# Feed-forward weight sums: the first sum of each unit moved from VectorE to an adding DMA sent from GpSimd

### What is the reference?

```
def _swiglu(x, w_gu, w_down):
    gu = x @ w_gu
    return (jax.nn.silu(gu[..., :D_FF]) * gu[..., D_FF:]) @ w_down

# in each of the two layers:  x is 512 x 1024, D_FF = 2816
h = _rms(x) * (1.0 + sc2) + sh2
x = x + g2 * _swiglu(h, ffn_w_gu[i], ffn_w_down[i])
```

### Which lines change?

S1 is no longer made by VectorE from the ring. GpSimd sends two DMAs for each unit: the first copies A21 from HBM into the buffer of S1, the second, sent when the first has landed, adds A22 from HBM to it. S1 has two buffers by turns (units 0 and 1 use the first, from unit 2 on they alternate), each a quarter of the raw h, whose rows of 256 float32 stand 2 KB apart; S4, which had two, has one. The waits follow: the sums S2 and the rounding of S1 wait for the adding DMA, S3 for the ring blocks, and S4 for the S4 product of the unit before.

```diff
-        self.summed, self.joined = Step(chip, "seven_summed", 4 * n), Step(chip, "seven_joined", 2 * n)
+        self.summed, self.joined = Step(chip, "seven_summed", 3 * n), Step(chip, "seven_joined", 2 * n)
+        self.loaded = Step(chip, "seven_loaded", 16 * n, chip.tally("seven_loaded"))
+        self.added = Step(chip, "seven_added", 16 * n, chip.tally("seven_added"))
...
+    def first_sum(self, d):
+
+        return (d - 1) % 2 if d >= 2 else 0
...
-    def sum1(self, dve, d, freed=None):
-        self.c.wait_block(dve, self.blocks[d])
-        self.c.wait_block(dve, self.blocks[d] + 1)
-        if d:
-            self.wait_done(dve, d - 1, self.S1)
+    def sum1(self, pool, d, freed=None):
+        if d == 1 or d >= 3:
+            self.wait_done(pool, max(d - 2, 0), self.S1)
         if freed:
-            freed(dve)
-        a21, a22 = (self.in_ring(self.c.ring, self.blocks[d] + 1, n) for n in range(2))
-        dve.tensor_tensor(self.s1[0], a21, a22, ALU.add).then_inc(self.summed.sem, 1)
+            freed(pool)
+        s1, half = self.s1[self.first_sum(d)][0], SLOT // 2
+        a21, a22 = (self.c.io["stream"][self.blocks[d] + 1, :, n * half:(n + 1) * half] for n in range(2))
+        source = [a.rearrange("p (k n) -> p k n", k=self.QUARTER) for a in (a21, a22)]
+        pool.dma_start(s1, source[0]).then_inc(self.loaded.sem, 16)
+        pool.wait_ge(self.loaded.sem, self.loaded.of(16 * d + 15))
+        pool.dma_start(s1, source[1], accum_op=ALU.add).then_inc(self.added.sem, 16)
+
+    def wait_sum1(self, eng, d):
+        eng.wait_ge(self.added.sem, self.added.of(16 * d + 15))
 
     def sum2(self, dve, d, freed=None):
...
-        dve.wait_ge(self.summed.sem, self.summed.of(4 * d))
-        dve.tensor_tensor(self.s2[0], self.s1[0], self.place(d, self.A11, 0), ALU.subtract)\
+        self.c.wait_block(dve, self.blocks[d])
+        self.wait_sum1(dve, d)
+        dve.tensor_tensor(self.s2[0], self.place(d, self.S1, 0), self.place(d, self.A11, 0), ALU.subtract)\
            .then_inc(self.summed.sem, 1)
 
     def sum4(self, dve, d, freed=None):
-        if d >= 2:
-            self.wait_done(dve, d - 2, self.S4)
+        if d:
+            self.wait_done(dve, d - 1, self.S4)
...
@@ def ffn, vector
         forms.make(dve, 0)
-        seven.sum1(dve, 0, lambda eng: forms.wait_made(eng, 0))
         forms.make(dve, 1)
         first_product(0)
         seven.sum2(dve, 0, lambda eng: forms.wait_made(eng, 1))
...
-                seven.sum1(dve, n)
                 seven.sum2(dve, n)
                 seven.sum3(dve, n)
...
-                seven.sum4(dve, n, forms.wait_last if n == 1 else None)
+                seven.sum4(dve, n)
...
-            seven.sum1(dve, n)
             evict(p, 5)
...
     def gpsimd(pool):
+        seven.sum1(pool, 0, lambda eng: forms.wait_made(eng, 0))
+        seven.sum1(pool, 1)
+        seven.sum1(pool, 2, forms.wait_last)
+        for d in range(3, len(units)):
+            seven.sum1(pool, d)
         tail.gpsimd(pool)
```

More of the change, by code:

```diff
@@ L2450, in place @@
             return self.in_ring(ring, x + 1, i == self.A22)
-        return {self.S1: self.s1, self.S2: self.s2, self.S4: self.s4[d % 2]}[i][low]
+        return {self.S1: self.s1[self.first_sum(d)], self.S2: self.s2, self.S4: self.s4}[i][low]
+    def first_sum(self, d):
+        return (d - 1) % 2 if d >= 2 else 0
     def high_place(self, d, i):
@@ L2496, in sum3 @@
         a21 = self.place(d, self.S3, 0)
+        self.c.wait_block(dve, self.blocks[d])
+        self.c.wait_block(dve, self.blocks[d] + 1)
         dve.tensor_tensor(a21, a21, self.place(d, self.A11, 0), ALU.subtract).then_inc(self.summed.sem, 1)
     def sum4(self, dve, d, freed=None):
-        if d >= 2:
-            self.wait_done(dve, d - 2, self.S4)
+        if d:
+            self.wait_done(dve, d - 1, self.S4)
         if freed:
             freed(dve)
-        dve.wait_ge(self.summed.sem, self.summed.of(4 * d + 1))
-        dve.tensor_tensor(self.s4[d % 2][0], self.place(d, self.A12, 0), self.s2[0], ALU.subtract)\
+        dve.wait_ge(self.summed.sem, self.summed.of(3 * d))
+        dve.tensor_tensor(self.s4[0], self.place(d, self.A12, 0), self.s2[0], ALU.subtract)\
            .then_inc(self.summed.sem, 1)
     def low(self, dve, d, i):
-        dve.wait_ge(self.summed.sem, self.summed.of(4 * d + (2 if i in (self.A11, self.S1) else 3)))
+        dve.wait_ge(self.summed.sem, self.summed.of(3 * d + (1 if i in (self.A11, self.S1) else 2)))
         dve.wait_ge(self.rounded.sem, self.rounded.of(7 * d + i))
@@ L2518, in high @@
             self.c.wait_block(act, self.blocks[d] + 1)
-        else:
-            n = {self.S1: 0, self.S2: 1, self.S3: 2, self.S4: 3}[i]
-            act.wait_ge(self.summed.sem, self.summed.of(4 * d + n))
+        elif i == self.S1:
+            self.wait_sum1(act, d)
+        else:
+            n = {self.S2: 0, self.S3: 1, self.S4: 2}[i]
+            act.wait_ge(self.summed.sem, self.summed.of(3 * d + n))
         if i < self.S3 and self.behind[d] is not None:
@@ L2712, in ffn @@
         behind[d] = downs[p - 1][0] + 2 if p else b0
-    seven = Seven(chip, units, behind, FF_LOWER, scratch(0, 1), scratch(1, 1), (scratch(0, 0), scratch(1, 0)), extra,
+    seven = Seven(chip, units, behind, FF_LOWER, (scratch(0, 1), scratch(1, 0)), scratch(1, 1), scratch(0, 0), extra,
                   forms.moving(), banks)
```

### Where does the old version spend its time?

How to read it: one execution, slowest core, us unless ns; L and a number is a source line. 1 busy time by engine, 2 the same in 40 slices (tenths; PEclk the granted TensorE clock), 3 DMA queues, 4 the chain that set the end, 5 groups by cost and what they waited for, 6 DMA issues and landing times.

```text
span 2514.1 us, 37753 instructions
## 1 busy us (share of the span) xinstructions
PE 2441.0 (97%) x15762; PEld 2030.6 (81%) x15762; DVE 1594.8 (63%) x2225; ACT 1084.2 (43%) x1621; POOL 542.5 (22%) x190
## 2 busy tenths in 40 slices
PE   8998989999999999999999999999999999999999
PEld 7747875798989878789898878999877877777776
DVE  5678767796868775388666653666417526666505
ACT  5653544352524435444343432333334335444523
POOL 0412103100000244520000033323132433111132
PEclk7999999999999999999999999999999999999999
DMA  7122344235354343124323322212222222111121
GB/s 288 67 92 76 74 106 176 87 110 192 118 176 160 126 166 111 51 84 157 112 101 101 118 105 92 77 68 84 76 84 99 90 84 101 67 51 68 59 90 61
DMA packets 94409, 264.26 MB, mean 105 GB/s; under 512 B 55200, under 2 KB 55840, under 8 KB 69280
## 3 DMA queue, kind: packets, MB, share of 16 engines
q1 hardware_dynamic: 91936, 253.46, 29.2%
q10 hardware_dynamic: 2304, 8.39, 0.9%
HBM read 256.05 MB, written 5.78 MB: 104 GB/s over the span
## 4 chain that ended last, share of the span: by engine, by line
PE 78%; DVE 12%; ACT 3%; issue 3%; DMA 2%; POOL 1%; SPq 0%; DVEq 0%; ACTq 0%; POOLq 0%
PE bank L356 14%; PE bank L358 14%; PE bank L357 14%; PE bank L2561 5%; PE bank L2563 5%; PE bank L2564 5%; PE bank L289 2%; PE bank L287 2%; PE bank L288 2%; DVE q_rope L4629 1%; PE bank L4093 1%; PE bank L4406 1%; PE bank L915 1%; PE bank L265 1%; PE bank L266 1%
## 5 line engine op out<-in xcount | busy, mean ns | idle before, releaser
L387 POOL TENSOR_TENSOR ring_low<-ring,w_high 128x2048 fp32r<-128x2048 f32 (+1 forms) x102 | 466.4, 4573 | 1729.4 <-ACT w_high L377 1729.4
L377 ACT ACTIVATE w_high<-ring 128x2048 fp32r<-128x2048 f32 (+1 forms) x134 | 247.0, 1849 | 268.3 <-PE bank L358 256.6
L356 PE MATMUL bank<-h_high,w_high 128*128 128x512 f32 (+1 forms) x584 | 234.9, 402 | 0.2 <-DVEq L3934 0.2
L358 PE MATMUL bank<-h_high,ring_low 128*128 128x512 f32 (+1 forms) x584 | 232.4, 398 | 0.0
L357 PE MATMUL bank<-h_low,w_high 128*128 128x512 f32 (+1 forms) x584 | 230.9, 395 | 0.0
L356 PE MATMUL bank<-z_high,w_high 128*128 128x512 f32 x380 | 151.4, 398 | 5.1 <-DVE z_low L4587 1.5
L358 PE MATMUL bank<-z_high,ring_low 128*128 128x512 f32 x380 | 150.5, 396 | 0.0
L357 PE MATMUL bank<-z_low,w_high 128*128 128x512 f32 x380 | 149.9, 395 | 0.0
L356 PE MATMUL bank<-hidden_high,w_high 128*128 128x512 f32 x352 | 139.5, 396 | 0.0
L358 PE MATMUL bank<-hidden_high,ring_low 128*128 128x512 f32 x352 | 139.5, 396 | 0.0
L357 PE MATMUL bank<-hidden_low,w_high 128*128 128x512 f32 x352 | 138.6, 394 | 0.0
(11 more groups left out here) (559 smaller groups left out, 6556.6 us busy)
## 6 DMA issues: line engine op xcount, KB each, us to landing
ring<-in_stream SPq DMA_DIRECT2D x186, 1024.0 KB, 4.8
ada_slot<-in_ada_next SPq DMA_DIRECT2D x40, 512.0 KB, 4.1
ada_slot<-in_gains SPq DMA_DIRECT2D x17, 512.0 KB, 4.0
ada_slot<-in_first SPq DMA_DIRECT2D x16, 512.0 KB, 4.5
scale_weights<-in_first SPq DMA_DIRECT2D x4, 1024.0 KB, 22.9
inverse<-scratch_inverse SPq DMA_DIRECT2D x32, 128.0 KB, 3.3
x_res<-in_x SPq DMA_DIRECT2D x2, 1024.0 KB, 8.5
w_first<-in_first SPq DMA_DIRECT2D x2, 1024.0 KB, 12.5
```

The source lines that it names most:

```text
L356: pe.matmul(out, w_high[:, k, cols], x_high, start=start, stop=False)
L358: return pe.matmul(out, w_low[:, k, cols], x_high, start=False, stop=stop)
L377: act.activation(self.high_buf[:, b % 2, 0:cols], self.c.ring[:, b % SLOTS, 0:cols], ACT.Copy)\
L387: pool.tensor_tensor(self.c.ring_low[:, b % SLOTS, 0:cols], self.c.ring[:, b % SLOTS, 0:cols], self.high_buf[:, b % 2, 0:cols].bitcast(F32 ...
```

### How long did it take before?

| | |
|---|---|
| time, median of 3 | 2511.23 us |
| span of the profiled execution | 2514.1 us |
| PE busy | 2441.0 us (97%) |
| DVE (VectorE) busy | 1594.8 us (63%) |
| ACT (ScalarE) busy | 1084.2 us (43%) |
| POOL (GpSimd) busy | 542.5 us (22%) |
| DMA, mean | 105 GB/s |
| first sum, DVE line 2484 | 20 instructions, median 1221 ns |

### Did it help?

The kernel now needs 0.98% more time.

The changed kernel takes 2537.55 us (median of 4, 2537.21 to 2538.33) against 2511.28 us; the ratio is 1.0098, 95% interval 1.0084 to 1.0113. It is 26.3 us slower, outside the predicted range of 2512 to 2534 us.

A forecast was written before the change was run, and what follows sets the result against it. The prediction took TensorE to set the pace in the units. From 2511.2 us it added 9.2 for idle TensorE at both feed-forward starts and took off 0.4, giving 2520 us, range 2512 to 2534 us.

The forecast's parts named there:

- a late S1 at the start of each feed-forward: Unit 0's S1 lands about 516.6 us, VectorE stands 6.4 us at S2, TensorE idles 4.6 us; both feed-forwards 9.2 us.
- TensorE sets the pace, and relieving VectorE gives back under 1 us: In the units, TensorE is busy 19.80 and 19.67 of 19.80 us; taking 24 us off VectorE returns under 1 us.
- The added traffic fits: In the units, the 1 MB per unit that the DMAs add should fit.
- The single S4 buffer can be afforded: In each unit VectorE waits some 2 us for an S4 product, affordable with the sum gone.
- A slack of 1.8 us between VectorE's rest of S2 and TensorE: At unit 0, the rest of S2 ends at 523.44 us and TensorE wants it at 525.26 us.
- The pair of DMAs takes 10 us: At unit 0, two 512 KB transfers of 4.0 us, plus 2 us estimated for sending from GpSimd and adding.
- Later units do not wait: From unit 2 S1 is fetched over a unit ahead; unit 1's comes about when the late VectorE asks for it.
- The rival that came near: At each feed-forward's start, adding much slower than copying costs 10 us more per start, 2540 us; no chance of its own.

The follow-up runs named there:

- the kernel with unit 0's copy alone: Against the kernel with only unit 0's first sum by DMA, unit 0's adding DMA is left out, so S1 is A21 alone: 2514.46 us.

### Why was the prediction wrong?

The kernel became slower for the reason that was forecast, a late S1 at the start of each feed-forward, but by 26.3 us where 9 were forecast; the time lies above the range.

**Main cause.** S1 of units 0 and 1 comes from two DMAs in a row and lands after VectorE asks for it; VectorE works in program order, so TensorE goes without operands behind it. Units 0 to 2 of the two feed-forwards together took 143.1 us instead of 120.6. With VectorE making S1 of units 0 and 1 again and 16 of the 20 DMA pairs kept, the kernel took 2514.8 us, where the change has 2537.6 and the kernel before 2511.3. With the DMA pairs kept for unit 0 alone it took 2533.3 us.

**TensorE sets the pace, and relieving VectorE gives back under 1 us: right.** In the groups of units behind the first one, where no S1 is late, the times are the same to 0.1 us. At the start the freed 1.2 us only became a longer wait for ScalarE's gate (1.46 us, 0.23 before).

**The added traffic fits: right but for a few us.** The kernel with 16 of 20 pairs was 1.0012 (1.0001 to 1.0022) of before, 2.9 us.

**The single S4 buffer can be afforded: right.** The forecast had VectorE wait some 2 us in a unit for it; in the changed kernel it waited 1.0 us in 12 of the 20 units. With all sums by VectorE and only the buffers changed the kernel took 2510.7 us, ratio 0.9995 (0.9984 to 1.0005).

**A slack of 1.8 us between VectorE's rest of S2 and TensorE: right.** Measured from the first of the two matmuls that set the bits of the banks just ahead of unit 0, VectorE's S2 began 9.4 and 7.0 us later than before in the two feed-forwards, and TensorE's product with it 7.5 and 5.3 us later (13.66 and 11.46 us behind those matmuls, 6.12 before). The slack took 1.9 and 1.6 us.

**The pair of DMAs takes 10 us: mis-sized.** The 10 us were two plain transfers of 4.0 us and 2 us for sending and adding that no row gave. For unit 0 the pair took 12.3 and 10.4 us from the first send to S2. The adding DMA landed after 6.0 us in both; the copy took 5.8 us in the first feed-forward and 4.0 in the second. A block of the ring moved beside the copy in both, but more of it in the first (0.84 MB against 0.43 MB until the addition was sent), which is the likely reason and was not isolated. VectorE stood 9.06 and 7.09 us, not 6.4, and TensorE's start on S2 was late by 12.9 us in all instead of 9.2. TensorE's idle time at unit 0 was 4.4 and 4.9 us, close to the forecast 4.6, but in the first that is luck: another 3.2 us of the lateness passed with TensorE busy, nearly all of it at the low clock.

The Trainium skill, "DMA: Bandwidth & Descriptors", section on the anatomy of one DMA from GpSimd, gives 2.0 us plus the bytes at 436 GB/s; my estimate from it is 3.2 us for 512 KB. Here the copies landed after 3.7 us at best (median 4.1), and the adding DMAs after 5.5 at best (median 8.6), so both lie above that estimate. From send to landing (min/median/max), copies and then adding DMAs of the changed kernel:

```profile
DMA to landing us min/median/max: 3.7/4.1/8.5
```
```profile
DMA to landing us min/median/max: 5.5/8.6/10.3
```

**Later units do not wait: this step failed.** It said that unit 1's S1 comes about when the late VectorE asks for it. In the second feed-forward that held. In the first the copy and the addition took 14.8 us (528.65 to 543.51), VectorE stood 6.41 us, and TensorE 5.7 us with a slow product behind it, some 7.3 us in all. Two things had been left out. One is the length of the pair: the addition took 8.8 us beside 1.05 MB of the ring, where the same addition in the second feed-forward, with no ring block beside it, took 5.5 us. The copy took 5.6 us with no ring block beside it, against 3.9 us in the second feed-forward; why is open. The other is what stands behind S2 and S3 of unit 1 in VectorE's program: the join of unit 0's bank d, which TensorE needs for the last product of unit 0. Before, it ended 0.95 us before it was wanted, so nearly all of VectorE's wait reached TensorE. An estimate from these rows: VectorE asked at 537.10 us, so with a pair of 10 us it would have stood 1.5 us and TensorE about 1 us.

With unit 0's sum put back on VectorE alone, where the start was on time, this wait by itself kept the kernel at 2530.5 us. In its first feed-forward S2 stood 7.88 us; less the 1.14 us by which VectorE came earlier without its own sum, and less the 0.95 us of slack, that is 5.8 us, against the 5.7 us that TensorE stood. Holding unit 2's copy back until unit 1's addition had landed did not bring S1 sooner: S2 of unit 1 began at 534.49 us, against 534.46. The Trainium skill, "DMA: Bandwidth & Descriptors", section "Issuing engines are not separate DMA queues", says that DMAs started by the sync and gpsimd engines run on the same 16 DMA engines and interleave; the trace agrees that they share, with 1.05 MB of the ring and 0.52 MB of the addition within the same 8.9 us, the bulk of the ring's block first.

**The clock behind a wait: not in the sum at all.** The prediction counted idle TensorE only. Behind the 3.5 us wait of the first feed-forward the granted clock was 0.50 for 5.3 us, and 25 matmuls took the time of 45; behind the 3.6 us of the second, where the S2 product took 5.26 us instead of 2.83, the same:

```profile
1148.00:1153.20 5.20, 5.20 (x24) 5.20 (x25) 5.20 (x6) 2.51 (x3) 1.28 (x1) 0.50 0.52 81
```

Of the 22.4 us lost in units 0 to 2 of both feed-forwards 15.0 are waits; nearly all of the other 7.4 is this. Some 3 us of it ran while VectorE was late anyway and cost nothing more. What came on top is 2.4 us at the S2 product of the second feed-forward and 1.5 us at the product behind the join (4.34 us instead of 2.83). So the 22.4 us are about 12.9 for the late start, 5.7 for the join and 3.9 for the clock.

**The rival that came near.** The prediction gave 2540 us if adding is much slower than copying, by 10 us more per start. Its number is close to the measured 2537.6 us, its mechanism is not: adding is slower (6.0 against 4.0 us), but the pair at the start took only 2.3 and 0.4 us more than assumed.

### What carries over to other kernels?

When an instruction of an engine that works in program order gets a later operand, list everything behind it in its program and find the first item that another engine needs, also for the work in hand and not only for the work that the operand belongs to; the smallest slack on that list (here 0.95 us, at a join) is what the delay may use without cost. A chain of two DMAs has to be priced with what else moves at that time, and a wait of TensorE with the slow clock that follows it. Where a DMA is to take over an addition, give it to the units whose buffer comes free a unit ahead, and leave the first ones on the engine; here even that brought no time, since the relieved engine was not the bottleneck.

### What did the runs show of the hardware?

An adding DMA moves slower than a copy of the same size between the same places. In the second feed-forward of the changed kernel the pair of unit 1 ran with no ring block beside it; copy (1144.65 to 1148.80 us) and addition (1148.80 to 1155.00 us), GB/s in 40 equal slices:

```profile
GB/s 0 0 0 0 0 0 0 0 0 79 0 0 0 0 79 118 118 39 276 355 355 395 355 434 395 395 474 355 434 355 119 0 0 0 0 0 0 0 0 0
...
q0 software_dynamic: 144, 0.52, 34.9%
```
```profile
GB/s 0 0 0 0 0 0 0 0 0 0 0 0 13 73 139 165 178 192 185 185 165 165 205 205 198 205 192 205 198 178 192 106 33 7 0 0 0 0 0 0
...
q0 software_dynamic: 528, 0.52, 54.1%
```

The copy went in 144 packets at up to 474 GB/s, the addition in 528 packets at about 200, and the bulk of each began some 1.9 us after its send (the 19th slice of 0.104 us and the 13th of 0.155 us). The split into more packets may be what makes it slow; that was not tested.

The granted clock was at its lower level (1.2 of 2.4 GHz) behind waits of TensorE of 2.8 to 6.5 us in these traces, and TensorE then ran products of 24 matmuls in up to 5.3 us instead of 2.83. The 2.8 us are those of the kernel with unit 0's copy alone, where the product behind took 4.43 us; the 6.5 us those of the kernel with only unit 0's sum back on VectorE, where it took 5.28.
